# A two-block transformer in one program: layer-norm statistics as one number per token instead of a broadcast tile

## The chip, the cores and the metric

One core of one Trainium2 chip runs the program. The metric is the device time of one execution in microseconds, here the median of three runs. One more execution was taken with the hardware profiler; all rows below are of that one.

## The reference, cut to what matters

Two transformer blocks of width 1024 run one after the other over 256 tokens (272 with 16 meta tokens in part of the second): latent attention and gated linear attention, convolutional feed-forwards with a gated embedding, a short convolution, a forgetting attention, four SwiGLU feed-forwards. Around each mixer and feed-forward stands a layer norm of the residual sum, ten in all; inside the first attention an RMS norm stands over two groups of channels (512 and 256).

```
def layer_norm(x, g, b):
    mu = mean(x, -1)
    var = mean(square(x - mu), -1)
    return (x - mu) * rsqrt(var + EPS) * g + b

def rms_norm(x, g):
    return x * rsqrt(mean(square(x), -1) + EPS) * g

x = layer_norm(ALPHA * x + mixer(x), ...)     # four of ten
x = layer_norm(ALPHA * x + ffn(x), ...)       # six of ten
c_q, c_kv = rms_norm(c_q, q_norm), rms_norm(c_kv, kv_norm)
```

## The kernel before

**Layout.** An activation of 1024 channels lies as eight tiles, n = 0 to 7, of 128 channels (the partitions) by 256 or 272 tokens (the columns). So the mean over the channels of a token runs across partitions and tiles.

**The stream.** All weights come as 557 units of 128x1024 f32 in the order of use, into seven slots. SyncE loads unit u when unit u-7 is used up. ScalarE (ACT) copies a unit, rounded to fp32r, to `w_hi` (`hi`, L361), VectorE (DVE) subtracts it from the unit for `w_lo` (`lo`, L780), both four units ahead of the product (`hi_next`, `lo_next`). Activations are split in the same way (`a_hi`, `a_lo`). Each product is three matmuls, w_hi by x_hi, w_hi by x_lo, w_lo by x_hi (`three`, L1229 to L1231), so a unit is 24 matmuls, and TensorE (PE) takes a unit when its `w_lo` is there. The PSUM banks 0 to 3 go round with the units; 6 and 7 hold the sums of the norms.

**A layer norm.** DVE adds a product's PSUM result to ALPHA x (`residual`, L796) tile by tile; ACT squares each tile of y (`squares`, L376). GpSimd (POOL) adds tiles 0 to 5 of y and of the squares into acc1 and acc2 (`sums`, L759). PE multiplies 128x128 ones as the stationary operand by acc1, acc2 and tiles 6 and 7 (`stats`, L1273, L1277), so that the sum over channels stands on all 128 partitions for each token; an f32 product stands as two records. It then runs 24 products of ones by ones into bank 5 (`keep_busy`, L1240). ACT loads the Sqrt table (L383), makes mean² (L394) and the mean (L395); DVE the variance (L802, L804); ACT the root (L397); DVE the reciprocal of 128x256 (L814). Tile by tile DVE subtracts the mean (`less_mean`, L808) and multiplies (L818), ACT makes x (L400) and a_hi (L404), DVE a_lo (L824). All three queues run in the order written. The next product's `opening` takes three units at once, k by k, as each a_lo comes.

**The inner RMS norm** (from L541): ACT copies and squares six tiles of the first product, PE sums them by ones (L1414), DVE and ACT make the reciprocal root for two groups, and DVE and ACT make b_hi and b_lo (L1040, L550, L1044); PE waits for four tiles of b_lo and starts.

**Where it stands.** The norms follow the first attention (`mla`), the convolutional feed-forwards `ffn0` and `ffn1`, the gated linear attention (`gla`), `ffn2`, `conv`, `ffn3`, `ffn4`, the forgetting attention (`att`) and `ffn5`, whose output is the result. After ffn0 and ffn1 two units of an embedding's projection (`project`) stand around the sums, and the embedding (L481 to L494, L950 to L956) follows the next product with a Sigmoid. In mixers and feed-forwards ACT and DVE do the splits of later units in turn with squares and residuals, in a written order.

## Time and profile before

| | |
|---|---|
| median of three runs (lowest, highest) | 1892.37 us (1892.29, 1892.68) |
| the profiled execution, its span | 1894.09 us, 1892.2 us |
| PE busy, records | 1832.4 us (97%), 14488 |
| DVE busy | 1153.0 us (61%) |
| ACT busy | 987.6 us (52%) |
| POOL busy | 107.9 us (6%) |
| read from memory, mean rate | 294.57 MB, 156 GB/s |

A busy time is the sum over an engine's instructions, each with the line of the kernel that issued it; the span runs from the first to the last instruction, and what lies between it and the execution's own time is outside the program. The chain of waits goes back from the last instruction, at each step to what released it. A bracket at the end of a line names the idle time ahead of an instruction and what ended it. The granted clock is the share of TensorE's full clock.

### The profile page before, as it was taken

Reading aid. Unit: us, or ns where it says so; the run is one execution under the profiler, and the core shown is the slowest. Engines: PE = TensorE matmul, PEld = TensorE weight load, DVE = VectorE, ACT = ScalarE, POOL = GpSimd, SP = SyncE. Lnnn points to the kernel's source line nnn. Section 1 sums busy time; section 2 is a strip of 40 time slices with the busy share of each in tenths; the row PEclk is TensorE's granted clock in tenths of the full one; section 3 lists DMA queues with packets and bytes.
Section 4 is the critical chain, followed back from the end, with each engine's and each line's share of the span. In section 5 each row is a group of like instructions: output and inputs, shape, how many; then the busy total and the mean of one; then the engine's idle time right before and its main releaser. Section 6 shows DMA issues by size and latency. Waiting matters only on the chain.

```text
span 1892.2 us, 33523 instructions
## 1 busy us (share of the span) xinstructions
PE 1832.4 (97%) x14488; PEld 1788.0 (94%) x14488; DVE 1153.0 (61%) x1778; ACT 987.6 (52%) x1564; POOL 107.9 (6%) x112
## 2 busy tenths in 40 slices
PE   8998999999999999999999999999999999899997
PEld 8888999998889999999999999999999999899997
DVE  6555798656457986565555766554545555665554
ACT  5555676556436765554444446443554444665443
POOL 0001100010012001000010020001000001020001
PEclk9999999999999999999999999999999999999999
DMA  5332465545414555455554544555444554235552
GB/s 193 112 101 94 158 189 184 186 145 177 147 46 169 184 188 187 150 177 176 171 177 139 174 144 162 173 178 175 138 150 157 187 186 161 90 113 197 182 188 90
DMA packets 85044, 297.80 MB, mean 157 GB/s; under 512 B 10496, under 2 KB 13440, under 8 KB 84896
## 3 DMA queue, kind: packets, MB, share of 16 engines
q1 hardware_dynamic: 82400, 294.16, 46.6%
q8 instruction: 114, 1.87, 0.4%
q10 hardware_dynamic: 2496, 1.49, 0.3%
q14 instruction: 34, 0.28, 0.0%
HBM read 294.57 MB, written 1.05 MB: 156 GB/s over the span
## 4 chain that ended last, share of the span: by engine, by line
PE 85%; DVE 7%; ACT 4%; POOL 1%; issue 1%; DMA 1%; ACTq 0%; SPq 0%; DVEq 0%; POOLq 0%
PE ps L1229 27%; PE ps L1231 27%; PE ps L1230 27%; POOL acc L759 1%; DVE w_lo L780 1%; ACT w_hi L361 1%; DVE var L814 1%; ACT x L400 1%; DMA raw<-stream 1%; ACT a_hi L404 1%; PE ps L1277 0%; PE ps L1401 0%; DVE y L808 0%; PE ps L1626 0%; ACT L383 0%
## 5 line engine op out<-in xcount | busy, mean ns | idle before, releaser
L780 DVE TENSOR_TENSOR w_lo<-raw,w_hi 128x1024 fp32r<-128x1024 f32 x557 | 691.4, 1249 | 428.8 <-ACT w_hi L361 302.4
L1229 PE MATMUL ps<-a_hi,w_hi 128*128 128x256 f32 (+1 forms) x2336 | 665.9, 285 | 13.9 <-DVE a_lo L824 7.0
L361 ACT ACTIVATE w_hi<-raw 128x1024 fp32r<-128x1024 f32 x557 | 581.0, 1051 | 184.4 <-DMA raw<-stream 161.3
L1231 PE MATMUL ps<-a_hi,w_lo 128*128 128x256 f32 (+1 forms) x2336 | 663.9, 284 | 0.0
L1230 PE MATMUL ps<-a_lo,w_hi 128*128 128x256 f32 (+1 forms) x2336 | 663.2, 284 | 0.0
L1229 PEld LDWEIGHTS ps<-a_hi,w_hi 128*128 128x128 f32 x2336 | 442.9, 190 | 19.3 <-issue 11.3
L1231 PEld LDWEIGHTS ps<-a_hi,w_lo 128*128 128x128 f32 x2336 | 443.0, 190 | 0.0
L1230 PEld LDWEIGHTS ps<-a_lo,w_hi 128*128 128x128 f32 x2336 | 441.2, 189 | 0.2
L1229 PE MATMUL ps<-h_hi,w_hi 128*128 128x256 f32 (+1 forms) x1376 | 390.5, 284 | 5.1 <-DVE h_lo L1144 2.3
L1231 PE MATMUL ps<-h_hi,w_lo 128*128 128x256 f32 (+1 forms) x1376 | 390.0, 283 | 0.0
L1230 PE MATMUL ps<-h_lo,w_hi 128*128 128x256 f32 (+1 forms) x1376 | 389.4, 283 | 0.0
L1229 PEld LDWEIGHTS ps<-h_hi,w_hi 128*128 128x128 f32 x1376 | 259.5, 189 | 6.6 <-issue 2.2
L1230 PEld LDWEIGHTS ps<-h_lo,w_hi 128*128 128x128 f32 x1376 | 259.7, 189 | 0.1
L1231 PEld LDWEIGHTS ps<-h_hi,w_lo 128*128 128x128 f32 x1376 | 259.7, 189 | 0.0
L1229 PE MATMUL ps<-b_hi,w_hi 128*128 128x272 f32 (+1 forms) x616 | 179.5, 291 | 7.1 <-DVE b_lo L1044 2.9
L1231 PE MATMUL ps<-b_hi,w_lo 128*128 128x272 f32 (+1 forms) x616 | 177.0, 287 | 0.0
L1230 PE MATMUL ps<-b_lo,w_hi 128*128 128x272 f32 (+1 forms) x616 | 176.6, 287 | 0.0
L459 ACT ACTIVATE h_hi<-tmp 128x256 fp32r<-128x256 f32 (+1 forms) x132 | 55.8, 423 | 202.9 <-DVE tmp L906 173.0
L1229 PEld LDWEIGHTS ps<-b_hi,w_hi 128*128 128x128 f32 x616 | 117.4, 191 | 9.9 <-issue 5.6
L1230 PEld LDWEIGHTS ps<-b_lo,w_hi 128*128 128x128 f32 x616 | 117.4, 191 | 0.6 <-issue 0.5
L1231 PEld LDWEIGHTS ps<-b_hi,w_lo 128*128 128x128 f32 x616 | 117.3, 190 | 0.0
L376 ACT ACTIVATE work<-y 128x256 f32<-128x256 f32 (+1 forms) x80 | 33.2, 422 | 132.9 <-DVE y L796 129.1
(229 smaller groups left out, 1562.2 us busy)
## 6 DMA issues: line engine op xcount, KB each, us to landing
raw<-stream SPq DMA_DIRECT2D x557, 512.0 KB, 3.4
x<-xT SPq DMA_DIRECT2D x1, 1024.0 KB, 6.9
out<-x SPq DMA_DIRECT2D x8, 128.0 KB, 1.7
work<-pT ACTq DMA_DIRECT2D x2, 256.0 KB, 2.7
par<-params ACTq DMA_DIRECT2D x1, 283.5 KB, 4.5
tmp<-causal ACTq DMA_DIRECT2D x1, 208.0 KB, 2.4
con<-consts ACTq DMA_DIRECT2D x1, 194.5 KB, 6.2
tmp<-pos ACTq DMA_DIRECT2D x1, 128.0 KB, 14.9
```

The costliest lines, as they stand in the source:

```text
L361: nc.scalar.activation(w_hi[:, u % SLOTS, :], raw[:, u % SLOTS, :], ACT.Copy).then_inc(w_hi_ready, 1)
L376: nc.scalar.activation(sq[:, n, cols], y[:, n, cols], ACT.Square).then_inc(sq_ready, 1)
L400: nc.scalar.activation(x[:, n, cols], y[:, n, cols], ACT.Identity, scale=pcol("ln_g", KD * k + n), bias=pcol("ln_b", KD * k + n)).then_inc ...
L404: nc.scalar.activation(a_hi[:, n, cols], y[:, n, cols], ACT.Identity, scale=pcol("ln_g", KD * k + n), bias=pcol("ln_b", KD * k + n)).then_ ...
L459: nc.scalar.activation(h_hi[:, bass.ds(j, 1), cw], f_h[:, jb:jb + 1, 0:n_cols], ACT.Copy).then_inc(h_hi_ready, 1)
L759: ins = nc.gpsimd.tensor_tensor(acc[:, cw], first, src[:, n, cw], ALU.add)
L780: nc.vector.tensor_tensor(w_lo[:, u % SLOTS, :], raw[:, u % SLOTS, :], w_hi[:, u % SLOTS, :].bitcast(F32), ALU.subtract).then_inc(w_lo_rea ...
L814: link(nc.vector.reciprocal(var[:, cw], var[:, cw]))
L1229: nc.tensor.matmul(dst, wh, xh, start=first, stop=False, skip_group_check=True)
L1230: nc.tensor.matmul(dst, wh, xl, start=False, stop=False, skip_group_check=True)
L1231: return nc.tensor.matmul(dst, wl, xh, start=False, stop=last, skip_group_check=True)
```

## The change

y and the squares become the stationary operand and one column of ones the moving one, so that a sum is one number for each token, tokens on the partitions, two blocks of 128 (or three of 96 that overlap by 8, for 272). Mean, variance, root and reciprocal are taken on those few columns. A second matmul with the row as a broadcast stationary operand and the identity moving (`spread`) brings mean and reciprocal root back to all partitions in PSUM, from where DVE reads them. DVE makes x of tile 0, so ACT begins with a_hi. POOL adds seven tiles (eight in ffn0 and ffn1), and the RMS norm's squares too. `keep_busy` goes from 24 to 3 and 6 (2 and 6 in the RMS norm, 12 to 0 around the embedding's projection, whose second unit is cut in two halves around the spreads). The RMS norm's reader waits tile by tile. The splits of the last units ahead of a norm move ahead of the last residuals and squares; the tables of Sqrt and Sigmoid are loaded earlier; the convolutional feed-forward closes with two units and not three. The SyncE count for the output follows, and the semaphores are named anew.

```diff
+def token_blocks(cw):
+    if cw.start:
+        return [(META, P), (META + P, P)]
+    return [(0, 96), (88, 96), (176, 96)]
...
+        row_mean = cols[:, 20:23]
+        row_var = cols[:, 24:27]
+        row_c = cols[:, 28:32]
...
# ScalarE: layer_norm, the closing of the feed-forward, the inner RMS norm
-            def layer_norm(k, cols):
-                n_cols = cols.stop - cols.start
-                warm(ACT.Sqrt)
-                act.wait_ge(stats_ready, k + 1)
-                nc.scalar.activation(var[:, cols], ps[:, 6, 0:n_cols], ACT.Square, scale=1.0 / D).then_inc(meansq_ready, 1)
-                nc.scalar.activation(mu[:, cols], ps[:, 6, 0:n_cols], ACT.Copy, scale=1.0 / D).then_inc(mean_ready, 1)
+            def layer_norm(k, cw, after=None):
+                blocks, rows = len(token_blocks(cw)), token_blocks(cw)[0][1]
                 act.wait_ge(var_ready, k + 1)
-                nc.scalar.activation(var[:, cols], var[:, cols], ACT.Sqrt).then_inc(std_ready, 1)
+                nc.scalar.activation(row_var[0:rows, 0:blocks], row_var[0:rows, 0:blocks], ACT.Sqrt).then_inc(std_ready, 1)
+                if after is not None:
+                    hi_next(after)
...
+                    if k == 9 or n >= 1:
+                        nc.scalar.activation(x[:, n, cw], y[:, n, cw], ACT.Identity, scale=pcol("ln_g", KD * k + n),
+                                             bias=pcol("ln_b", KD * k + n)).then_inc(x_ready, 1)
...
-                for half in range(2):
-                    last = BASE[f"down{f}"] + 11 * half + 10
-                    each_unit(f"down{f}", down, 10, 11 * half)
-                    squares(LN[f"ffn{f}"], range(4 * half, 4 * half + 4), cw)
+                k = LN[f"ffn{f}"]
+                last = BASE[f"down{f}"] + 21
+                each_unit(f"down{f}", down, 10)
+                squares(k, range(4), cw)
+                hi_next(BASE[f"down{f}"] + 10)
+                each_unit(f"down{f}", down, 10, 11)
+                if conv:
                     hi_next(last)
+                squares(k, (4, 5), cw)
+                hi_next(last + 1 if conv else last)
+                squares(k, (6, 7), cw)
             def projected(l, i):
...
+            warm(ACT.Sqrt)
             u = BASE["mla_in"]
             for n in range(7):
...
-            nc.scalar.activation(c_rstd, c_rstd, ACT.Sqrt).then_inc(c_std, 1)
+            nc.scalar.activation(row_c, row_c, ACT.Sqrt).then_inc(c_std, 1)
...
# GpSimd
+            for acc, first, last in ((acc1, 0, 4), (acc2, 4, 6)):
+                for n in range(first + 1, last):
+                    pool.wait_ge(c_copied, 2 * n + 2)
+                    before = c_sq[:, first, :] if n == first + 1 else acc[:, TOK]
+                    ins = nc.gpsimd.tensor_tensor(acc[:, TOK], before, c_sq[:, n, :], ALU.add)
+                    ins.then_inc(c_pooled if n == last - 1 else pool_step, 1)
+                    if n < last - 1:
+                        steps[0] += 1
+                        pool.wait_ge(pool_step, steps[0])
...
-                sums(k, 6, cols_of[name])
+                sums(k, pooled_of[name], cols_of[name])
...
# VectorE: layer_norm, closings, the inner RMS norm
-                dve.wait_ge(meansq_ready, k + 1)
-                link(nc.vector.scalar_tensor_tensor(var[:, cw], ps[:, 7, 0:n_cols], 1.0 / D, var[:, cw],
-                                                    ALU.mult, ALU.subtract))
-                nc.vector.tensor_scalar(var[:, cw], var[:, cw], 0.0, EPS, ALU.max, ALU.add).then_inc(var_ready, 1)
+                blocks, rows = len(token_blocks(cw)), token_blocks(cw)[0][1]
+                mean, spread = row_mean[0:rows, 0:blocks], row_var[0:rows, 0:blocks]
+                dve.wait_ge(stats_ready, k + 1)
+                nc.vector.tensor_scalar(mean, ps[0:rows, 6, 0:blocks], 1.0 / D, None, ALU.mult).then_inc(mean_ready, 1)
+                dve.wait_ge(mean_ready, k + 1)
+                link(nc.vector.tensor_tensor(spread, mean, mean, ALU.mult))
+                link(nc.vector.scalar_tensor_tensor(spread, ps[0:rows, 6, 4:4 + blocks], 1.0 / D, spread, ALU.mult, ALU.subtract))
+                nc.vector.tensor_scalar(spread, spread, 0.0, EPS, ALU.max, ALU.add).then_inc(var_ready, 1)
                 def less_mean(n):
                     steps[0] += 1
-                    nc.vector.tensor_tensor(y[:, n, cw], y[:, n, cw], mu[:, cw], ALU.subtract).then_inc(dve_step, 1)
-                dve.wait_ge(mean_ready, k + 1)
-                less_mean(0)
-                less_mean(1)
+                    nc.vector.tensor_tensor(y[:, n, cw], y[:, n, cw], ps[:, 7, 0:n_cols], ALU.subtract).then_inc(dve_step, 1)
+                    return steps[0]
+                dve.wait_ge(mean_spread, k + 1)
+                lessened = [less_mean(0)]
                 dve.wait_ge(std_ready, k + 1)
-                link(nc.vector.reciprocal(var[:, cw], var[:, cw]))
+                nc.vector.reciprocal(spread, spread).then_inc(rstd_ready, 1)
+                lessened += [less_mean(1), less_mean(2)]
+                dve.wait_ge(rstd_spread, k + 1)
+                made = 0
                 for n in range(KD + 1):
                     if n < KD:
-                        dve.wait_ge(dve_step, steps[0] - min(1, KD - 1 - n))
-                        nc.vector.tensor_tensor(y[:, n, cw], y[:, n, cw], var[:, cw], ALU.mult).then_inc(normed, 1)
-                    if n + 2 < KD:
-                        less_mean(n + 2)
+                        dve.wait_ge(dve_step, lessened[n])
+                        nc.vector.tensor_tensor(y[:, n, cw], y[:, n, cw], ps[:, 6, 0:n_cols], ALU.mult).then_inc(normed, 1)
+                    if n == 0 and k < 9:
+                        dve.wait_ge(normed, KD * k + n + 1)
+                        steps[0] += 1
+                        made = steps[0]
+                        nc.vector.tensor_scalar(x[:, n, cw], y[:, n, cw], pcol("ln_g", KD * k + n), pcol("ln_b", KD * k + n),
+                                                ALU.mult, ALU.add).then_inc(dve_step, 1)
+                    if n + 3 < KD:
+                        lessened.append(less_mean(n + 3))
                     if n >= 1 and k < 9:
                         m = n - 1
                         dve.wait_ge(x_hi_ready, X_SPLIT[split] + m + 1)
+                        if m == 0:
+                            dve.wait_ge(dve_step, made)
...
+                    if half and conv:
+                        lo_next(last)
                     for n in range(4):
                         if n < 3:
                             dve.wait_ge(down_tile, 6 * f + 3 * half + n + 1)
                         else:
+                            if half:
+                                lo_next(last + 1 if conv else last)
                             dve.wait_ge(unit_done, last + 1)
                         residual(LN[f"ffn{f}"], 4 * half + n, 4 * (1 - half) + n, cw)
-                    lo_next(last)
+                    if half == 0:
+                        lo_next(last)
             def head_mask(t):
...
+                        ahead = i >= 5
+                        for back in reversed(range(per)):
+                            if ahead:
+                                lo_next(u - back)
                         dve.wait_ge(unit_done, u + 1)
                         residual(k, i // per, (u - per + 1) % BANKS, cw)
                         for back in reversed(range(per)):
-                            if i - back >= early:
+                            if i - back >= early and not ahead:
...
+            nc.vector.tensor_scalar(row_c[:, 0:2], ps[:, 6, 0:2], 1.0 / 512, EPS, ALU.mult, ALU.add).then_inc(c_var, 1)
+            nc.vector.tensor_scalar(row_c[:, 2:4], ps[:, 6, 2:4], 1.0 / 256, EPS, ALU.mult, ALU.add).then_inc(c_var, 1)
...
+            nc.vector.reciprocal(row_c, row_c).then_inc(c_rstd, 1)
+            dve.wait_ge(c_spread, 1)
...
# TensorE
+            def sums(k, cw, pooled):
+                blocks = token_blocks(cw)
+                rows = blocks[0][1]
+                def column(at_col, src, first=False, last=False):
+                    for j, (at, _) in enumerate(blocks):
+                        ins = nc.tensor.matmul(ps[0:rows, 6, at_col + j:at_col + j + 1], src[:, at:at + rows], ones[:, 0:1],
+                                               start=first and j == 0, stop=last, skip_group_check=True)
+                    return ins
+                pe.wait_ge(sums_ready, 2 * k + 1)
+                ins = column(0, acc1, True, pooled == KD)
+                for n in range(pooled, KD):
+                    pe.wait_ge(y_ready, KD * k + n + 1)
+                    column(0, y[:, n, :], False, n == KD - 1)
                 pe.wait_ge(sums_ready, 2 * k + 2)
-                for bank, acc in ((6, acc1), (7, acc2)):
-                    nc.tensor.matmul(ps[:, bank, 0:n_cols], ones[:, :], acc[:, cw], start=True, stop=False, skip_group_check=True)
+                ins = column(4, acc2, False, pooled == KD)
                 for n in range(pooled, KD):
-                    for bank, src, ready in ((6, y, y_ready), (7, sq, sq_ready)):
-                        pe.wait_ge(ready, KD * k + n + 1)
-                        ins = nc.tensor.matmul(ps[:, bank, 0:n_cols], ones[:, :], src[:, n, cw], start=False,
-                                               stop=n == KD - 1, skip_group_check=True)
+                    pe.wait_ge(sq_ready, KD * k + n + 1)
+                    ins = column(4, sq[:, n, :], False, n == KD - 1)
                 ins.then_inc(stats_ready, 1)
-                keep_busy(busy)
+            def spread(k, cw, bank, row, ready, done):
+                blocks = token_blocks(cw)
+                rows = blocks[0][1]
+                pe.wait_ge(ready, k + 1)
+                for j, (at, _) in enumerate(blocks):
+                    ins = nc.tensor.matmul(ps[:, bank, at - cw.start:at - cw.start + rows],
+                                           row[0:rows, j:j + 1].to_broadcast([rows, P]), ident[0:rows, 0:rows],
+                                           start=True, stop=True, skip_group_check=True)
+                ins.then_inc(done, 1)
+            def stats(k, cw):
+                sums(k, cw, 7)
+                spread(k, cw, 7, row_mean, mean_ready, mean_spread)
+                keep_busy(3)
+                spread(k, cw, 6, row_var, rstd_ready, rstd_spread)
+                keep_busy(6)
...
+            for at, acc in ((0, acc1), (2, acc2)):
+                pe.wait_ge(c_pooled, at // 2 + 1)
+                for b, (tokens, _) in enumerate(token_blocks(TOK)):
+                    ins = nc.tensor.matmul(ps[:, 6, at + b:at + b + 1], acc[:, tokens:tokens + P], ones[:, 0:1],
+                                           start=at == 0 and b == 0, stop=True, skip_group_check=True)
...
-            keep_busy(24)
+            keep_busy(2)
+            pe.wait_ge(c_rstd, 1)
+            for j in range(4):
+                ins = nc.tensor.matmul(ps[:, 6, j * P:(j + 1) * P], row_c[:, j:j + 1].to_broadcast([P, P]), ident,
+                                       start=True, stop=True, skip_group_check=True)
+            ins.then_inc(c_spread, 1)
+            keep_busy(6)
...
+            project(0, 0, (0, 1, 2, 3))
+            sums(LN["ffn0"], TOK, 8)
+            project(0, 1, (0, 1))
+            spread(LN["ffn0"], TOK, 7, row_mean, mean_ready, mean_spread)
+            spread(LN["ffn0"], TOK, 6, row_var, rstd_ready, rstd_spread)
+            project(0, 1, (2, 3))
```

## Rows read from the trace of the kernel before

**Rows 1.** The chain that ended last, its shares by engine.

```profile
PE 85%; DVE 7%; ACT 4%; POOL 1%; issue 1%; DMA 1%; ACTq 0%; SPq 0%; DVEq 0%; POOLq 0%
```

**Rows 2.** Windows: length, busy PE PEld DVE ACT POOL (records), clock, DMA, GB/s.

```profile
34.40:45.80 11.40, 8.49 (x64) 7.93 (x63) 9.21 (x16) 5.24 (x9) 0.00 (x0) 0.96 0.16 49
45.80:51.70 5.90, 5.90 (x27) 5.90 (x28) 2.70 (x7) 2.34 (x5) 0.00 (x0) 0.50 0.00 0
...
210.03:218.35 8.32, 7.95 (x61) 7.47 (x60) 7.74 (x14) 4.67 (x10) 0.00 (x0) 1.00 0.21 65
...
408.34:417.65 9.31, 8.26 (x62) 7.79 (x61) 6.72 (x13) 6.16 (x12) 0.00 (x0) 1.00 0.50 175
430.00:441.00 11.00, 11.00 (x95) 11.00 (x94) 10.83 (x20) 8.82 (x16) 0.00 (x0) 1.00 0.70 224
...
583.07:592.58 9.51, 8.22 (x62) 7.75 (x61) 6.96 (x13) 3.29 (x9) 0.86 (x2) 1.00 0.18 58
...
1016.89:1026.09 9.20, 8.11 (x61) 7.47 (x60) 6.95 (x13) 5.59 (x11) 0.00 (x0) 1.00 0.46 162
...
1125.60:1134.97 9.37, 8.38 (x61) 7.74 (x61) 6.86 (x13) 3.37 (x9) 0.34 (x1) 1.00 0.16 58
...
1598.40:1607.34 8.94, 7.95 (x60) 7.47 (x60) 6.70 (x13) 5.49 (x11) 0.00 (x0) 1.00 0.45 166
...
1681.95:1691.03 9.08, 8.22 (x62) 7.75 (x61) 6.61 (x13) 4.68 (x10) 0.44 (x1) 1.00 0.18 65
...
1878.35:1892.20 13.85, 2.58 (x12) 1.92 (x11) 8.26 (x20) 7.67 (x14) 0.00 (x0) 0.73 0.22 76
```

**Rows 3.** Timeline behind attention: start us, us, engine line operation, [idle before <-releaser].

```profile
210.07 0.42 DVE L796 SCALAR_TENSOR_TENSOR y<-x,ps 128x256 f32<-128x256 f32 x1 [2.96 <-PE ps L1231]
...
210.96 1.28 ACT L383 ACT_TABLE_LOAD   x1
...
212.66 0.38 ACT L394 ACTIVATE var<-ps 128x256 f32<-128x256 f32 x1 [0.21 <-PE ps L1277]
...
214.41 1.75 DVE L814 RECIPROCAL var<-var 128x256 f32<-128x256 f32 x1
216.19 0.43 DVE L818 TENSOR_TENSOR y<-y,var 128x256 f32<-128x256 f32 x1
...
217.78 0.42 DVE L824 TENSOR_TENSOR a_lo<-x,a_hi 128x256 fp32r<-128x256 f32 x1 [0.15 <-ACT a_hi L404]
```

**Rows 4.** Chain and timeline: the nearest small operations, in order of time.

```profile
86.16 0.16 DVE L860 RECIPROCAL cols<-cols 128x2 f32<-128x2 f32 x1
...
212.46 5.52 PE L1240 MATMUL ps<-ones 128*128 128x128 f32 x48
...
475.19 1.68 PE ps L1546 x16
```

**Rows 5.** Lines by form: a VectorE operation that reads PSUM | busy, mean ns | idle.

```profile
L1051 DVE TENSOR_TENSOR y<-ps,tmp 128x256 f32<-128x256 f32 x1 | 0.4, 417 | 0.0
```

**Rows 6.** Timeline and chain: unit 4 of attention's first product.

```profile
24.44 1.23 DVE L780 TENSOR_TENSOR w_lo<-raw,w_hi 128x1024 fp32r<-128x1024 f32 x1 [0.17 <-ACT w_hi L361]
...
25.97 0.13 PE ps L1229
```

**Rows 7.** Timeline around ffn0's norm: POOL's last add, a wait in the embedding.

```profile
404.16 0.74 POOL L759 TENSOR_TENSOR acc<-acc,work 128x256 f32<-128x256 f32 x1
...
427.20 0.39 PE L1229 MATMUL ps<-a_hi,w_hi 128*128 128x256 f32 x1 [0.87 <-DVE w_lo L780]
```

**Rows 8.** Timeline of POOL ahead of the gated attention's norm.

```profile
575.68 1.72 POOL L759 TENSOR_TENSOR acc<-acc,work 128x256 f32<-128x256 f32 x1
...
583.21 0.73 POOL L759 TENSOR_TENSOR acc<-acc,work 128x256 f32<-128x256 f32 x1
```

**Rows 9.** Timeline and window: products behind a short idle.

```profile
556.69 0.36 PE L1229 MATMUL ps<-h_hi,w_hi 128*128 128x256 f32 x1 [2.00 <-DVE h_lo L1144]
...
557.00:558.00 1.00, 1.00 (x7) 1.00 (x6) 1.00 (x4) 0.02 (x1) 0.00 (x0) 0.50 0.00 0
```

More of the change, by code:

```diff
@@ L328, in build @@
         cols_of = {name: slice(0, T) if name in ("ffn2", "conv", "ffn3") else TOK for name in LN}
+        pooled_of = {name: 8 if name in ("ffn0", "ffn1") else 7 for name in LN}
         def each_unit(phase, body, n=None, first=0):
@@ L509, in plain @@
                     hi_next(BASE[phase] + i)
-                for i in range(dict(PHASES)[phase]):
-                    if i >= early:
+                last = dict(PHASES)[phase] - 1
+                for i in range(last + 1):
+                    if early <= i < last or i == last and per > 1:
                         hi_next(BASE[phase] + i)
+                    if i == last - 1 and per == 1:
+                        hi_next(BASE[phase] + last)
                     if i % per == per - 1:
@@ L535, in _ @@
             act.wait_ge(zeroed, 2)
+            warm(ACT.Sqrt)
             u = BASE["mla_in"]
@@ L578, in _ @@
                 attention(8 * half, 8, 8 * half, 128, 256, sm_m, pt_m)
+            warm(ACT.Sqrt)
             plain("mla_o", LN["mla"], TOK, 2)
@@ L584, in _ @@
             projected(0, 0)
[L585 removed]
+            layer_norm(LN["ffn0"], TOK, BASE["proj0"] + 1)
             projected(0, 1)
@@ L1429, in _ @@
                         for k in range(4):
+                            if half == 0 and i == 0 and q == 0:
+                                pe.wait_ge(c_split, k + 1)
                             ins = three(ps[:, u % BANKS, q * SEQ:(q + 1) * SEQ], *tile(u, 4 * q + k),
@@ L1494, in mla_o @@
                 pe.wait_ge(w_lo_ready, u + 1)
+                if second == 0 and j >= 2:
+                    pe.wait_ge(y_ready, KD * LN["mla"] + j - 1)
                 for k in range(8):
@@ L1602, in _ @@
             ffn(1, a_hi, a_lo, "ln2")
-            project(1, 0)
-            stats(LN["ffn1"], TOK, 6, 0)
-            project(1, 1)
-            keep_busy(12, (BASE["gate1"] + 3) % BANKS)
+            project(1, 0, (0, 1, 2, 3))
+            sums(LN["ffn1"], TOK, 8)
+            project(1, 1, (0, 1))
+            spread(LN["ffn1"], TOK, 7, row_mean, mean_ready, mean_spread)
+            spread(LN["ffn1"], TOK, 6, row_var, rstd_ready, rstd_spread)
+            project(1, 1, (2, 3))
             stream_product("gate1", TOK, a_hi, a_lo, "ln3")
@@ L1724, in _ @@
                 ins.then_inc(unit_done, 1)
-            stats(LN["att"], TOK, 6)
+            stats(LN["att"], TOK)
             ffn(5, a_hi, a_lo, "ln8")
-            stats(LN["ffn5"], TOK, 6, 0)
+            stats(LN["ffn5"], TOK)
 def _tiles(w):
```

88 lines of the change are left out of this document (39 added, 49 removed).

## The prediction

> **What bounds the kernel now.** I read the chain of waits by engine first [rows 1]: TensorE (PE) holds 85% of it, so the kernel is a row of products, and little is to be won outside the places where PE stops. The windows view comes second, cut at those places [rows 2]. Each line is one normalisation: from the end of the last product ahead of it to the first product behind it. The reader is to see that PE looks busy there (7.95 of 8.32 us behind the first attention), yet with 61 records, where 11.00 us of steady products hold 95: these are sums by ones and 48 dummy products, and nothing of the model moves. Ten such stretches (ffn1's and ffn3's repeat ffn0's 9.31 and ffn2's 9.20 within 0.05), with the RMS norm inside attention at 11.40, are the change's only ground, some 100 us. The third view is the timeline of one gap, for what it is made of [rows 3]: behind attention the last product ends at 210.03, the sums are read at 212.66 (part A, 2.63), and the next product starts at 218.35 (part B, 5.69). B holds a reciprocal of 1.75 over 128x256 values, of which each row repeats the same 256 numbers.
>
> **A gap with 256 tokens.** Part A loses the wide sums and gains columns. A column of ones against a 128x128 stationary block is two records of f32, two blocks to a tile: four records. No row shows that form; the nearest are 16 small products in 1.68 (0.105 each) and the dummies, 5.52 for 48 (0.115) [rows 4]. From below it could cost the moving column alone, near nothing; from above, a steady product's 0.116 a record plus a load not hidden, double. I take 0.105, so 0.42 a tile. Behind the last product stand the residual (0.42 [rows 3]), columns of y7, of the second pooled tile and of the last square in series, and 0.24 of handoffs (the last sum to its reader took 0.21 [rows 3]): 0.42 + 3 x 0.42 + 0.24 = 1.92. The last square lies beside the first two.
>
> Part B loses the wide square, copy, variance, Sqrt and reciprocal. It gains four VectorE (DVE) operations on 128x2 numbers; a reciprocal of that shape takes 0.16 [rows 4], with its handoff I take 0.20, so 0.80, and a ScalarE (ACT) root, for which no row of two columns stands: 0.38 for 256 [rows 3] is the upper end, and I take 0.2: the root is done 1.06 after the sums. One less_mean stands ahead of the reciprocal in DVE's queue; that puts the reciprocal's end near 1.40. The spread of rstd is four records, 0.46, with its drain: the first mult starts at 2.09. In the old gap it starts 3.53 behind the sums (212.66 to 216.19 [rows 3]). From there the order matters: DVE now has mult, x of tile 0, less_mean, mult, less_mean (0.44 + 0.28 + 3 x 0.34) ahead of a_lo(0), which starts 1.74 behind the mult, and 0.43 + 0.14 later PE starts: 2.31 against the old 2.16, where ACT made x and a_hi in series. So B is 2.09 + 2.31 = 4.40 and the gap 6.32, **-2.0** against 8.32. What is late next is DVE's queue, no longer ACT. With 272 tokens there are three blocks, six records to a column and a spread: A 2.57, B 4.84.
>
> The mults and subtracts now read PSUM. Row L1051, a tensor_tensor with a PSUM operand of the same shape, takes 417 ns [rows 5], and L818 without one 430 [rows 3]: no difference, so I cost it at nothing. The Trainium skill (VectorE: DVE Perf Modes, "The TRN2 errata — SBUF-src ops pay a fixed extra latency per instruction") gives an operation from PSUM 62 more fixed cycles at 0.96 GHz. By it, five operations on the path would give an estimated 0.3 us a gap and the sum 3 us less; the rows are against it.
>
> **The other gaps, in order of time.** *The RMS norm in attention*: the old stretch ends with a first product at 45.80 at half clock, and by 51.70 there are 27 products [rows 2]. The new ACT queue loads the Sqrt table ahead of the first copy; that is 1.28 (the load in the first gap [rows 3]) and a spare operation on the engine whose w_hi the splitting DVE waits for. w_lo of unit 4 ends at 25.67, and PE starts that unit at 25.97 [rows 6], so there is 0.3 of slack, and I expect PE to lose 1.35. mla_in's end moves from 34.40 to 35.8. Eight column records and drain to 36.85; DVE, root, reciprocal to 37.7; eight spread records to 38.85; mult, b_hi, b_lo to a first product at 40.35. Then DVE paces k by k (0.73 each) for 12 products until 42.95, and 15 products at 0.116 end at 44.7 where the old count stood at 51.7: **-7.0**. Without the stall -8.7 (unit 4 may be covered), with the clock at half -4.6 (spreads +0.92, 15 products +1.5).
>
> *ffn0 and ffn1*: PE does a projection unit inside the gap. POOL now pools all eight tiles: its last add, which ended at 404.90 (404.16 + 0.74 [rows 7]), comes after four more adds and behind a w_lo that DVE now does ahead of the last residuals: about 411.25. PE, through with its first projection unit at 408.34, waits for it. Against that the old gap's reader waited for a Sqrt load anyway, the projection's second half now lies beside the normalisation, and the embedding's wait of 0.87 for a w_lo at 427.20 [rows 7] goes since that w_lo is done earlier. I take **-0.6** each; from -2.2 (the sums hidden) to +1.0 (POOL later still).
>
> *gla*: POOL is the last to arrive in the old gap, its add ends at 583.94, 0.87 behind the last product [rows 8]. The new one adds one more tile, two adds: 0.87 + 2 x 0.73 + two columns 0.84 + 0.19 = 3.36, and 4.40 = 7.76 against 9.51: **-1.75**. *att* is alike with 0.43: 7.4 against 9.08, **-1.7**. *conv* by the same sum with 272 tokens is 8.15 of 9.37, but there a w_lo is moved next to POOL's adds, of which one may take 1.72 and not 0.73 [rows 8]: 8.95, **-0.4**. *ffn2, ffn3*: 2.57 + 4.84 + 0.45 for one add half slowed by the moved w_lo, 7.86 against 9.20: **-1.35** each. *ffn4*: 8.94 is the first gap and 0.6 of the same later sums, so 6.92: **-2.0**. *ffn5* (the last, 13.85, no product behind it): A -0.7, the first mult 3.53 to 2.09, and DVE's run with no a_lo shorter by 0.35: **-2.5**.
>
> Table loads moved ahead of the down products, and splits moved ahead of residuals, I cost at nothing outside the gaps: ACT and DVE are busy 8.8 and 10.8 of 11.00 us only in the embedding's stretch [rows 2], and elsewhere the four units split ahead cover a load of 1.3. If that cover is gone, each costs up to 1.3.
>
> **Sum.** -7.0 - 2.0 - 1.2 - 1.75 - 1.7 - 0.4 - 2.7 - 2.0 - 2.5 = -21.3 us. It is made against the profiled execution's 1894.09 (span 1892.2, 1.9 outside it), so 1872.8 for that; against the median 1892.37 of the runs it gives **1871**.
>
> **Rivals.** *B, the clock falls inside the gaps.* The dummies go from 48 records to 18, and PE waits more than it works. For it: after an idle of 2.00 at 556.69 the granted clock is 0.50 over seven products [rows 9], and it is 0.50 behind the RMS norm [rows 2]. Against it: the new gap is two us shorter, and its three waits are each below 1.5. A fall doubles the spreads (0.46) and costs the first products 0.1 each: 0.5 to 2.0, say 1.3 in eight gaps, 10 us: 1881. The Trainium skill (TensorE: Matmul & The Clock Gate, "What's actually happening") has the throttled state as the default and activity as what releases it; that speaks for B, and the half clock in rows 9 agrees.
>
> *C, POOL's sums are the bound.* One more tile each, and the splits put beside them: if two adds cost 1.72 for 0.73 [rows 8], 2.0 in seven gaps, 14 us: 1885. The Trainium skill (SBUF — State Buffer, "Who interferes with whom") says that DVE with two SBUF inputs contends with a reading GpSimd; the 1.72 beside 0.73 agrees. Against it: in four gaps POOL has its tiles long before. B and C together: 1889 to 1895, no change.
>
> *D, slower.* The clock falls in each of nine gaps and stays at half as behind the old RMS norm, 27 products at 0.218 and not 0.116 [rows 2]: 2.8, with 1.4 in the chain: 4.2 each, 38 us, against 21 won: 1909. It decides from 21.3 / 9 = 2.4 us a gap. Against it: of the old gaps only the longest, the RMS norm's, shows a clock that stays down.
>
> *E, the change doesn't do what it says*: the gap is set by the next units' splits and the stream, so that only the RMS norm and the last gap gain: 1883. *F*: no stall at unit 4 and POOL undisturbed, 1862.
>
> **Numbers.** Forecast 52%, B 23, C 9, B with C 5, D 5, E 3, F 3. The forecast's own range is 1865 to 1877; F's upper part, B, and most of C are wanted for 8 in 10: 1864 to 1885. A measurement of this kernel can tell about 0.2% (3.8 us) from no change: faster 0.90 (all but B with C and D), the same 0.05, slower 0.05.
>
> **What would show it.** In the new profile each gap's window should read 6.3 (mla), 6.9 (ffn4), 7.4 to 7.9 (att, gla, ffn2, ffn3) with the granted clock at 1.00; four column records 0.4 long; the first mult about 2.1 behind the sums; a first product released by DVE's a_lo, not by ACT; unit 4 of mla_in late by 1.35; POOL's last add near 411 in ffn0. Clocks of 0.5 to 0.8 in the gaps mean B or D, PE waiting for a pooled tile in mla, ffn2 or ffn4 means C, a first product released by w_lo E. Above 1885 or below 1864 the prediction is wrong.

## The result, and the profile of the changed kernel

The changed kernel takes 1889.93 us (median of 14 runs, 1884.92 to 1896.20) against 1892.45 (14 runs, 1890.15 to 1894.21): a ratio of 0.9984, 95% interval 0.9976 to 0.9991. It is 2.5 us faster, and 21 were forecast; the time lies above the predicted 1864 to 1885. The profiled execution took 1887.29 us, 6.8 less than that of before. Runs of the changed kernel lie 11 us apart, those of before 4.

First the share of busy time on the profile's page. TensorE has 128 records less and VectorE works 14 us less, as meant; POOL has 28 instructions and 22 us more.

```profile
PE 1823.4 (97%) x14360; PEld 1779.5 (94%) x14360; DVE 1138.8 (60%) x1806; ACT 974.7 (52%) x1536; POOL 130.3 (7%) x140
```

Then the windows of the norms, the same places as [rows 2]: the RMS norm, the stretch behind it, mla, ffn0, gla, ffn1, ffn2, conv, ffn3, ffn4, att, ffn5. Columns as there; the one after POOL is the granted clock.

```profile
37.41:41.70 4.29, 4.06 (x35) 3.84 (x34) 1.91 (x8) 1.40 (x4) 0.00 (x0) 1.00 0.41 129
41.70:47.60 5.90, 5.64 (x41) 5.04 (x42) 5.19 (x13) 4.67 (x9) 0.00 (x0) 1.00 0.13 32
204.66:211.83 7.17, 6.67 (x44) 6.34 (x42) 4.52 (x16) 2.00 (x5) 0.00 (x0) 0.76 0.25 73
401.99:411.70 9.71, 7.48 (x41) 7.02 (x41) 4.11 (x15) 3.62 (x7) 2.12 (x4) 0.70 0.26 85
576.23:586.81 10.58, 8.02 (x43) 7.85 (x43) 5.29 (x17) 2.00 (x5) 2.85 (x3) 0.68 0.16 52
777.04:785.48 8.44, 5.30 (x42) 4.85 (x41) 4.10 (x15) 3.62 (x7) 2.04 (x3) 1.00 0.25 91
1009.50:1017.59 8.09, 7.59 (x54) 7.23 (x55) 4.66 (x16) 2.05 (x5) 0.72 (x2) 0.79 0.50 182
1117.10:1129.96 12.86, 10.48 (x55) 10.23 (x55) 5.96 (x18) 2.48 (x6) 2.37 (x3) 0.60 0.12 42
1329.29:1336.69 7.40, 5.99 (x54) 5.64 (x55) 4.66 (x16) 2.06 (x5) 0.72 (x2) 1.00 0.60 198
1591.54:1601.48 9.94, 8.18 (x43) 7.93 (x43) 4.52 (x16) 2.00 (x5) 1.78 (x3) 0.66 0.39 149
1675.22:1685.89 10.67, 8.01 (x43) 7.84 (x43) 5.39 (x17) 1.99 (x5) 2.96 (x3) 0.68 0.18 57
1873.10:1885.30 12.20, 6.87 (x44) 6.29 (x42) 6.61 (x22) 5.20 (x10) 0.52 (x1) 0.80 0.26 87
```

Two columns tell the story. In the nine old gaps with a product behind them the clock is 1.00 ([rows 2]; ffn1 and ffn3, not shown there, too); here it is 0.60 to 0.79 in seven of these nine. It is not this one execution alone: the mean clock over the span is 0.980 to 0.987 in the 14 runs of the changed kernel, and 0.992 to 0.997 in the 54 of the kernel before that were timed beside the experiments. And POOL, idle in most of the old gaps, works 1.8 to 3.0 us inside gla, conv, ffn4 and att, the four that grew most, by 1.0 to 3.5 us.

The timeline of the gap behind attention, where POOL is not late (start, length, engine, operation, and in brackets the idle ahead of it and what ended it), answers to [rows 3]:

```profile
205.18 0.60 PE L1340 MATMUL ps<-ones,y 128*128 128x1 f32 x4 [0.17 <-DVE y L836]
...
206.71 0.16 DVE L844 TENSOR_SCALAR cols<-ps 128x2 f32<-128x2 f32 x1 [1.59 <-PE ps L1340]
206.93 0.71 PE L1362 MATMUL ps<-con,cols 128*128 128x128 f32 x4 [0.25 <-DVE cols L844]
...
208.33 1.11 PE L1362 MATMUL ps<-con,cols 128*128 128x128 f32 x4
...
209.49 0.42 DVE L865 TENSOR_TENSOR y<-y,ps 128x256 f32<-128x256 f32 x1 [0.67 <-PE ps L1362]
...
211.26 0.42 DVE L879 TENSOR_TENSOR a_lo<-x,a_hi 128x256 fp32r<-128x256 f32 x1
```

The parts are as forecast, but for one: the second spread takes 1.11 where the first, of the same four records, took 0.71. The clock falls between them.

The timelines of the gaps of gla and conv, POOL, VectorE and TensorE:

```profile
575.98 1.70 POOL L789 TENSOR_TENSOR acc<-acc,work 128x256 f32<-128x256 f32 x1
...
578.44 0.72 POOL L789 TENSOR_TENSOR acc<-acc,work 128x256 f32<-128x256 f32 x1
...
578.54 0.61 PE L1340 MATMUL ps<-ones,acc 128*128 128x1 f32 x4 [2.31 <-POOL acc L789]
579.90 0.92 PE L1340 MATMUL ps<-ones,work 128*128 128x1 f32 x4
...
1117.06 1.43 DVE L820 TENSOR_TENSOR w_lo<-raw,w_hi 128x1024 fp32r<-128x1024 f32 x1
1118.42 0.42 DVE L836 SCALAR_TENSOR_TENSOR y<-x,ps 128x272 f32<-128x272 f32 x1
...
1119.17 1.04 PE L1340 MATMUL ps<-ones,acc 128*96 128x1 f32 x6 [2.07 <-POOL acc L789]
```

In gla POOL is through at 579.16, 2.93 behind the last product (576.23). TensorE has waited 2.31 for acc1, which is done 0.7 before that; all four groups of columns then stand behind this wait, and the last of them is already slowed (0.92 for 0.61). In conv the moved w_lo stands ahead of the last residual and makes it 1.32 late; the columns take 1.04 a group where the ones of ffn3, at full clock, take about 0.65.

### The profile page after: what moved, and what is told of

Its sections match the earlier page's. It is cut to its first block, busy times and chain, and to the rows that moved or that the text cites. A ratio compares the mean times of both kernels' runs of the same rounds, so it can differ in the third digit from the quotient of the medians.

```text
span 1885.3 us, 33325 instructions
## 1 busy us (share of the span) xinstructions
PE 1823.4 (97%) x14360; PEld 1779.5 (94%) x14360; DVE 1138.8 (60%) x1806; ACT 974.7 (52%) x1536; POOL 130.3 (7%) x140
## 4 chain that ended last, share of the span: by engine, by line
PE 86%; DVE 6%; ACT 3%; POOL 2%; issue 1%; DMA 1%; ACTq 0%; POOLq 0%; DVEq 0%
PE ps L1294 27%; PE ps L1296 26%; PE ps L1295 26%; POOL acc L789 2%; DVE w_lo L820 1%; PE ps L1340 1%; PE ps L1362 1%; PE ps L1305 1%; ACT w_hi L374 1%; DMA icol<-pos 1%; DMA raw<-stream 1%; PE ps L1494 0%; PE ps L1732 0%; PE ps L1676 0%; DVE tmp L890 0%
## 5 line engine op out<-in xcount | busy, mean ns | idle before, releaser
L789 POOL TENSOR_TENSOR acc<-y 128x256 f32<-128x256 f32 (+1 forms) x10 | 7.9, 788 | 1417.8 <-ACT work L389 1417.8
```

Source lines behind the costliest of these rows:

```text
L789: ins = nc.gpsimd.tensor_tensor(acc[:, cw], first, src[:, n, cw], ALU.add)
```

## The experiments

Each was timed in up to five rounds beside the kernel before; its ratio to that stands with its interval. The first theory is that one-column sums let the clock fall; the rival, that POOL comes late and TensorE's idle does it. Each kernel has one trace, of one of its runs.

**POOL's part alone.**

```diff
-pooled_of = 8 in ffn0, ffn1; 7 elsewhere
+pooled_of = 6 in ffn0, ffn1, gla, conv, att; 7 elsewhere
 # sums(): tiles that POOL leaves come ahead of acc1, acc2
+if pooled == 6:
+    for n in (6, 7):
+        column(0, y[:, n, :], n == 6); column(4, sq[:, n, :])
 # att: the splits stand behind the last residuals and squares again
```

> The changed kernel with POOL's part alone undone where it was late: in ffn0, ffn1, gla, conv and att POOL adds six tiles (not eight or seven), TensorE sums tiles 6 and 7 first, while it would wait; att's splits stand behind its residuals. One moving column, the Sqrt load ahead of the first copy and the mixers' moved splits stay. If POOL's lateness is the largest part of what is missing, this alone gives 8 to 10 us against the changed kernel's 1889.9: about 1880.5, with gla, conv and att at 8.5 to 10.5. If the clock of the one-column sums is the larger part and falls all the same, 3 to 4 us: about 1886.

Measured 1881.19 (0.9941, 0.9927 to 0.9955): 8.7 us below the changed kernel. So POOL's part, which here takes in ffn0, ffn1 and att's splits, is the largest of the single ones. But the windows of gla and att, with no wait for POOL left in them, keep a clock of 0.66 and 0.78:

```profile
575.52:585.54 10.02, 8.96 (x51) 8.63 (x50) 5.31 (x17) 2.00 (x5) 1.47 (x1) 0.66 0.15 53
...
1672.70:1680.42 7.72, 7.47 (x51) 7.17 (x50) 5.69 (x17) 2.00 (x5) 0.56 (x1) 0.78 0.23 72
```

The mean clock of its five runs is 0.984 to 0.988, hardly above the changed kernel's. The rival is right on the time and wrong that the clock comes back with the idle gone.

**The width of the sums alone.**

```diff
-nc.tensor.matmul(ps[0:rows, 6, at_col + j:at_col + j + 1], src[:, at:at + rows], ones[:, 0:1], ...)
+nc.tensor.matmul(ps[0:rows, 6, 64 * (at_col + j):64 * (at_col + j + 1)], src[:, at:at + rows], ones[:, 0:64], ...)
```

> The changed kernel with one edit: the moving operand of the layer norms' column sums is 64 columns of ones, not one (the same number stands 64 times; VectorE reads one of them). The count of instructions, the waits and POOL's work stay. Theory 1 (the clock): the granted clock falls to half in the gaps because the sums move one column a record, and that is most of the 14 us missing. Then with 64 columns the clock stays at full: gap behind attention 7.16 to about 6.4, gla 10.58 to 9.0, conv 12.86 to 10.3, ffn4 9.94 to 8.2, att 10.67 to 9.1; in all some 9 us, about 1881. Theory 2 (POOL): TensorE's idle of 1.2 to 2.4 us before the sums, where it waits for POOL, is what the clock follows; it stays here, so gla, conv, ffn4 and att keep their half clock, and only the gaps without that idle (mla, ffn2) gain: 2 us, about 1888.

Measured 1884.87 (0.9959, 0.9947 to 0.9971), 5.1 less, between the two. The windows of mla, gla, conv, ffn4 and att:

```profile
203.00:209.71 6.71, 5.30 (x43) 4.75 (x42) 4.52 (x16) 2.00 (x5) 0.00 (x0) 1.00 0.22 78
577.48:587.32 9.84, 6.80 (x43) 6.49 (x43) 5.31 (x17) 1.99 (x5) 2.87 (x3) 0.83 0.16 57
1119.33:1132.09 12.76, 10.38 (x56) 10.07 (x55) 6.04 (x18) 2.49 (x6) 2.44 (x3) 0.60 0.13 45
1593.84:1601.55 7.71, 5.36 (x44) 4.95 (x43) 4.53 (x16) 2.00 (x5) 1.61 (x3) 1.00 0.51 189
1676.44:1685.34 8.90, 5.35 (x42) 4.94 (x43) 5.25 (x17) 1.99 (x5) 2.81 (x3) 1.00 0.19 64
```

With 64 columns the clock holds at about the same count of records, even in ffn4 and att, where TensorE waits for POOL nearly as long as before (1.06 and 2.27 us for 1.24 and 2.40). In gla and conv, with waits of 2.32 and 2.13, it does not: 0.83 and 0.60.

**Both, and the width taken back.** The first of two kernels has every gain found: 64 columns, POOL's part as above, the Sqrt load moved (below), the splits of the mixers and of att behind their residuals again. The second is the same but for `ones[:, 0:1]`.

> The fastest kernel so far (64 moving columns, Sqrt behind the third unit, the mixers' splits behind their residuals, six pooled tiles and TensorE's own tiles first in ffn0 and ffn1; 1877.2), and in gla, conv and att too POOL adds six tiles and TensorE sums tiles 6 and 7 first; att's splits stand behind its residuals again. If POOL's lateness (TensorE idle before the sums) is what lets the clock fall in these three, they come to 7.3 to 8.2 from 10.12, 10.93 and 9.93 with the granted clock at full: 6 to 8 us less, about 1870.5. If the two column groups more (0.9 each) eat what POOL's two adds less (1.4) give, and the clock falls as before, 1876 to 1877.

> The same kernel with one moving column instead of 64. Theory 1 (the one-column sums themselves let the clock fall): it falls in the gaps of mla, ffn2, ffn3, ffn4 and others although TensorE hardly waits for POOL any more, and the time is 4 to 6 us above the kernel with 64 columns. Theory 2 (only the idle lets it fall): the clock holds, and the two kernels differ by less than 1.5 us.

Measured 1869.44 (0.9881, 0.9867 to 0.9894) and 1874.84 (0.9913, 0.9900 to 0.9926). This is the cleanest pair: one edit, 5.4 us by the medians. The mean clock is 0.995 to 0.996 in the four runs of the first and 0.986 to 0.990 in the five of the second. The trace of the second is of its longest run (1880.26), so its windows show more than 5.4. Windows of mla, gla, conv, ffn4 and att, first with 64 columns, then with one:

```profile
202.00:210.25 8.25, 6.75 (x44) 6.31 (x42) 6.70 (x18) 2.00 (x5) 0.00 (x0) 0.79 0.20 64
573.16:580.43 7.27, 5.98 (x52) 5.57 (x50) 5.66 (x17) 2.00 (x5) 0.47 (x1) 1.00 0.23 72
1109.83:1118.01 8.18, 6.83 (x67) 6.42 (x65) 5.80 (x17) 2.06 (x5) 0.06 (x1) 1.00 0.18 70
1579.67:1587.35 7.68, 5.35 (x42) 4.94 (x43) 4.52 (x16) 2.00 (x5) 1.59 (x3) 1.00 0.54 199
1661.25:1668.51 7.26, 5.97 (x50) 5.56 (x50) 5.65 (x17) 2.00 (x5) 0.43 (x1) 1.00 0.27 73
```

```profile
201.51:208.75 7.24, 5.19 (x43) 4.75 (x42) 6.70 (x18) 2.00 (x5) 0.00 (x0) 1.00 0.22 76
573.23:582.09 8.86, 8.61 (x52) 8.44 (x50) 5.66 (x17) 2.00 (x5) 0.47 (x1) 0.62 0.17 59
1112.49:1122.95 10.46, 9.64 (x68) 9.40 (x66) 5.80 (x17) 2.06 (x5) 0.07 (x1) 0.67 0.17 55
1585.24:1594.01 8.77, 6.74 (x42) 6.50 (x43) 4.51 (x16) 1.99 (x5) 1.77 (x3) 0.81 0.46 173
1669.04:1678.21 9.17, 8.90 (x49) 8.62 (x50) 6.10 (x18) 2.39 (x6) 0.93 (x1) 0.63 0.19 63
```

In gla, with one column, TensorE is busy 8.61 of 8.86 us by the row, and the clock is 0.62; with 64 it is busy 5.98 of 7.27 at 1.00. The busy share of a row does not tell the reader what clock stands beside it. Both first forecasts came (1870.5; 4 to 6 us between the two), but for mla, which goes the other way: 1.00 with one column, 0.79 with 64; no run explains that. With 64 columns the gaps come near the forecast: 7.27 for 7.76 in gla, 8.18 for 8.95 in conv, 7.26 for 7.4 in att. In part that is chance, as this kernel pools fewer tiles and orders the splits otherwise: in gla the sums are read 2.66 behind the last product where 3.36 was forecast, and the next product starts 4.61 behind that for 4.40.

**Dummies, in the kernel before.**

```diff
-def stats(k, cw, pooled, busy=24):
+def stats(k, cw, pooled, busy=9):
```

> The kernel before the change with one edit: 9 dummy products behind the sums and not 24 (in the eight norms that had them), the number that the changed kernel has. If the 48 dummy records are what held the clock in the old gaps, it now falls in most of them at some point between the sums and the next product, and the first products behind run at half: 1 to 2.5 us in each, 8 to 16 in all, about 1902. If the wide sums alone hold it, the time stays within 2 us of 1892.

Measured 1905.95 (1.0074, 1.0061 to 1.0088): slower by 14 us. The gap of ffn2 and the six microseconds behind it, then the same six in the kernel before the change:

```profile
1018.24:1027.44 9.20, 4.76 (x31) 4.12 (x30) 6.96 (x13) 5.59 (x11) 0.00 (x0) 0.96 0.48 161
1027.44:1033.44 6.00, 6.00 (x26) 6.00 (x27) 5.61 (x16) 6.00 (x13) 0.00 (x0) 0.50 0.00 0
```

```profile
1026.09:1032.09 6.00, 6.00 (x48) 6.00 (x49) 5.61 (x16) 6.00 (x12) 0.00 (x0) 1.00 0.01 3
```

The gap is 9.20 as in [rows 2]; behind it 26 records run in 6.00 us where 48 did. So the dummies carried the clock, and a gap of VectorE and ScalarE work pays behind it, at the products. In the changed kernel the price is paid inside, as its columns and spreads are TensorE's.

**Dummies ahead of the sums, in the changed kernel.**

```diff
 def stats(k, cw):
+    pe.wait_ge(y_ready, KD * k + 6); keep_busy(5)
     sums(k, cw, 7)
```

> The changed kernel with one addition: five dummy products (ten records of 128 columns, 1.15 us at full clock) ahead of the sums of the eight gaps outside the embeddings, where TensorE otherwise waits for POOL (1.24 to 2.40 in gla, conv, ffn4, att) or for the last residual. The sums keep their one column and POOL stays late. Theory 1 (the one-column sums let the clock fall): the dummies run just ahead of the sums; the clock still falls in the gaps whose sums and spreads last longest, and the mla and ffn2 gaps grow by the dummies, some 0.7 each: about 1889 to 1891. Theory 2 (the idle before the sums lets it fall): with the idle filled the clock holds in gla, ffn4 and att, and their gaps shrink by 1 to 1.7 each, mla, ffn2 and ffn3 grow by 0.7: about 1886.

Measured 1889.98 (0.9982, 0.9973 to 0.9992), no change. In its windows mla, where TensorE did not wait for POOL, is 8.68 with the clock at 0.80; gla, where the dummies lie in the wait, has 1.00 and 8.88:

```profile
204.62:213.30 8.68, 7.59 (x52) 7.34 (x52) 4.52 (x16) 1.99 (x5) 0.00 (x0) 0.80 0.18 64
580.33:589.21 8.88, 6.41 (x54) 5.87 (x52) 5.29 (x17) 2.00 (x5) 2.84 (x3) 1.00 0.17 60
```

gla alone answers as the rival said. ffn4 and att, where it wanted the clock to hold, show 0.79 and 0.83, and ffn3, at 1.00 in the changed kernel's trace, 0.66. The gains and losses cancel.

**Fewer tiles pooled, everywhere but in the embeddings.** POOL adds six tiles, TensorE takes acc1, acc2, y6, its square, y7, its square in that order.

> The changed kernel with POOL adding six tiles as before the change (eight in ffn0 and ffn1 as in the change), and the columns in the order acc1, acc2, y6, squares of 6, y7, squares of 7, so that two column groups and not three stand behind the last residual. One moving column stays. Theory 2 (POOL late): TensorE's wait for POOL (2.31 in gla, 2.07 in conv, 1.24 in ffn4, 2.40 in att) falls below 1 (conv keeps 1.3, as its last residual is late behind a w_lo), and with the idle gone the clock holds: gla, att, ffn4 to 6.5 to 7.5, in all 12 us, about 1878. Theory 1 (clock by the one-column sums): the waits go, the half clock stays in most gaps: 0.45 in eight gaps and the waits' 5 us, less what half clock keeps: about 1883.

Measured 1886.35 (0.9975, 0.9964 to 0.9985), 3.6 less by the medians, but the interval overlaps the changed kernel's; neither number came. The trace is of its longest run (1892.06). TensorE's wait for POOL is 0.83 in gla, 0.38 in att and gone in conv and ffn4, and the clock is still 0.65 to 0.80 in all seven gaps outside the embeddings: with the idle gone it does not come back. The gap behind attention shows a second cost: six groups of columns (two in the first line) stand in a row behind the last product, where the change has four. Those ahead of y7 are not hidden, as TensorE takes them in order, after all products.

```profile
204.57 0.95 PE L1340 MATMUL ps<-ones,acc 128*128 128x1 f32 x8
205.38 0.58 PE L1340 MATMUL ps<-ones,y 128*128 128x1 f32 x4
...
206.72 0.58 PE L1340 MATMUL ps<-ones,work 128*128 128x1 f32 x4
```

So a seventh pooled tile seems right where POOL is in time, and wrong where it is late; no run changes that number alone. With 64 columns added the kernel had

> Both edits: 64 moving columns, POOL adds six tiles, two column groups behind the last residual. If the clock and POOL's lateness are two causes that feed each other, together they bring the gaps near the forecast: mla 6.0, ffn2 and ffn3 7.0, gla and att 6.5 to 7, ffn4 6.2, conv 9; some 15 us, about 1874.5. If one of them is the only cause, the time is that of the better of the two single edits, within 2 us.

and took 1881.72 (0.9940, 0.9928 to 0.9952): 8.2 below the changed kernel, where the two edits alone gave 5.1 and 3.6. Neither text came: the two losses add, and do not feed each other in the time.

**The Sqrt load of the RMS norm.**

```diff
-warm(ACT.Sqrt)            # ahead of the copies of mla_in
 for n in range(7):
     ...
+    if n == 2: warm(ACT.Sqrt)
```

> The changed kernel with one edit: the Sqrt table of the RMS norm is loaded behind the copies of mla_in's third unit, not ahead of the first copy. If the load ahead of the first copy is what stops TensorE for 3.31 us before unit 4 (w_lo of unit 4 ends 1.4 later than before the change), the wait falls to about 1.9 and, with a shorter idle, fewer products run at half clock behind it: 1.5 to 3 us less, about 1887.5. If the splits of units 4 to 6 are late anyway (the load only moves to a place where it delays the next w_hi), the wait moves to a later unit and the time stays at 1889 to 1890.

Measured 1886.46 (0.9970, 0.9959 to 0.9981), 3.5 less by the medians; the intervals overlap a little. The trace is of its longest run (1889.11). Timelines of unit 4 in the changed kernel, and its first product in this one:

```profile
22.92 1.28 ACT L396 ACT_TABLE_LOAD   x1
...
25.92 1.22 DVE L820 TENSOR_TENSOR w_lo<-raw,w_hi 128x1024 fp32r<-128x1024 f32 x1 [1.67 <-ACT w_hi L374]
27.20 0.58 PE L1294 MATMUL ps<-a_hi,w_hi 128*128 128x256 f32 x1 [3.31 <-DVE w_lo L820]
```

```profile
25.54 0.38 PE L1295 MATMUL ps<-a_hi,w_hi 128*128 128x256 f32 x1 [0.72 <-DVE w_lo L821]
```

In the changed kernel the products behind the stall run at a clock of 0.59 (28 to 31 us); with the load moved it is 1.00, and the RMS norm's sums start at 34.12 and not at 37.25. With the load in place they start at 37.2 to 37.8 in five traces, and at 35.8 and 35.6 in the two (POOL's part alone, 64 columns alone) where TensorE waited 1.07 and 2.24 and the clock held; so what the load costs differs from run to run.

**The mixers' splits back behind their residuals.** `ahead = False` in VectorE's `plain`, ScalarE's order likewise.

> The changed kernel with one part undone: behind mixers (mla, gla, conv) the splits of the last units stand behind the last residuals and squares again. If the moved w_lo is what makes the last residual late (0.79 behind the last product in gla, 1.32 in conv) and slows POOL's adds beside it (1.60 to 1.75 for 0.73), then gla's gap falls from 10.58 to about 9 and conv's from 12.86 to about 10.5, mla's stays: 4 us less, about 1886. If the splits behind the residual now end late for the next product, or the adds are slowed all the same by another split, the gaps stay and the time is 1889 to 1891.

Measured 1888.40 (0.9985, 0.9975 to 0.9995): 1.5 less, within the scatter, so not settled. In its trace, of one of the longest of twelve runs (1893.89), conv's gap is shorter (11.50 for 12.86), gla's longer (11.39 for 10.58), each at a clock of 0.70 with POOL at work in it.

**Three edits, and the embeddings.** The kernel with 64 columns, the Sqrt load moved and the splits back, and that kernel with six pooled tiles in ffn0 and ffn1:

> Three edits together: 64 moving columns in the layer norms' sums (alone 1884.9), the RMS norm's Sqrt load behind the third unit's copies (alone 1886.5), and the splits behind the last residuals of the mixers again. If they are three separate losses, their gains against the changed kernel's 1889.9 add: 5.0 + 3.4 + 2 to 4, about 1878. If two of them are one loss seen twice (the clock that falls because of POOL's lateness), 1881 to 1883.

> As the kernel with three edits, and in ffn0 and ffn1 POOL adds six tiles, not eight; TensorE sums tiles 6 and 7 itself and ahead of the pooled ones, while it waits for POOL there (1.57 in ffn0). If POOL sets these two gaps, each loses POOL's last four adds less what TensorE adds: 1.2 to 1.6 each, some 2.5 us below the kernel with three edits, about 1875.5. If the embedding's chain of VectorE behind them sets the time anyway, no more than 0.5 below it.

Measured 1882.81 (0.9947, 0.9935 to 0.9959), less than the sum of the single gains, and 1877.22 (0.9919, 0.9906 to 0.9931). The medians differ by 5.6, and five of the first kernel's six runs lie above every run of the second. But its trace is of the sixth, 1878.30, only 1.1 above the other's 1877.22, and TensorE's wait behind the first projection unit of ffn0 and ffn1 is together some 0.5 shorter there. So what the embeddings alone gain, and where, is not settled. POOL's part in gla, conv and att (with att's splits put back) gives another 7.8, to 1869.44.

**The clock in all traces.** Seven kernels have one moving column: the changed one, those with POOL's part alone, dummies, fewer pooled tiles, the load moved, the splits back, and the narrow one of the pair. Five have 64. The table gives the granted clock of each gap, lowest to highest, and in how many traces it is below 1.00.

| gap | one column, of 7 traces | 64 columns, of 5 |
|---|---|---|
| ffn2 | 0.63 to 1.00, 6 below | 1.00, none |
| ffn3 | 0.63 to 1.00, 6 | 1.00, none |
| ffn4 | 0.66 to 0.81, 7 | 1.00, none |
| mla | 0.76 to 1.00, 6 | 0.79 to 1.00, 1 |
| att | 0.63 to 0.83, 7 | 0.83 to 1.00, 1 |
| conv | 0.60 to 0.84, 7 | 0.60 to 1.00, 3 |
| gla | 0.62 to 1.00, 6 | 0.67 to 1.00, 4 |

In ffn2, ffn3 and ffn4 the clock goes with the width of the sums, in ffn4 with a wait for POOL in the gap too. In gla and conv with 64 columns it is below 1.00 in the seven windows in which TensorE waits for POOL (1.0 to 2.3 us), and 1.00 in the three without such a wait.

## Why the prediction was wrong, step by step

**The steps that failed** are two terms of the sum. It takes the clock as 1.00 in every gap and puts its fall (rival B) at nothing; and part A of gla, conv, ffn4 and att has POOL's two more adds too cheap (rival C). The runs show in their place a clock of 0.60 to 0.79 in seven of nine gaps, of which 64 columns give back 5.1 to 5.4 us, and a lateness of POOL worth 8.7. In gla part A came to 4.63 for 3.36 and part B to 5.95 for 4.40; in conv to 6.03 for 4.11 and 6.83 for 4.84.

Two of the reasons given against B did not hold. "Its three waits are each below 1.5" was wrong where POOL is late (2.31, 2.07, 2.40), and the clock fell in mla and ffn2 too, where TensorE did not wait for POOL. "The new gap is two us shorter" left out that the dummies had carried the clock: taking 30 of those records out of the old kernel costs 14 us. B also priced the spreads and the first products, and not the columns, which TensorE runs itself as well.

B and C at once had 5%, at 1889 to 1895, and 1889.93 lies there. That is in part luck: the two edits give back some 14 us where this rival had 18 to 24, and what is missing lies at unit 4, outside it. The table holds the gaps in us, with the granted clock; its last column is the kernel of 1869.44.

| gap | forecast | changed kernel | 64 columns, POOL in time |
|---|---|---|---|
| RMS norm, from its last product | 4.55 | 4.29 (1.00) | 4.28 (1.00) |
| mla | 6.32 | 7.17 (0.76) | 8.25 (0.79) |
| gla | 7.76 | 10.58 (0.68) | 7.27 (1.00) |
| ffn2 | 7.86 | 8.09 (0.79) | 7.46 (1.00) |
| conv | 8.95 | 12.86 (0.60) | 8.18 (1.00) |
| ffn3 | 7.86 | 7.40 (1.00) | 7.46 (1.00) |
| ffn4 | 6.92 | 9.94 (0.66) | 7.68 (1.00) |
| att | 7.4 | 10.67 (0.68) | 7.26 (1.00) |

In mla the last column carries two costs. The splits put back make its sums be read late; in the three other traces with them back and the clock at 1.00 that comes to 0.5 (7.24 and 7.25 for 6.71). The other 1.0 is the clock. Where the clock held, the durations were right. Columns: 0.455 a group (205.18 to 206.09 for two) for 0.42. The first mult 2.27 behind the sums (gla, 64 columns) for 2.09, 2.78 in mla with the clock falling. From mult to product 2.34 for 2.31. The tiny VectorE operations 0.16 with 0.04 between, as taken. VectorE reading PSUM takes 0.42 at L865, where the same operation without took 0.43 [rows 3]. The rule of the Trainium skill (VectorE: DVE Perf Modes, "The TRN2 errata — SBUF-src ops pay a fixed extra latency per instruction") that was weighed, 62 more cycles for an operation from PSUM, does not show here.

**Part A was mis-sized at POOL.** gla was forecast with POOL through 2.33 behind the last product; it was 2.93, as two of its adds took 1.60 and 1.70 beside w_lo. And not two groups of columns but all four stood behind TensorE's wait. In ffn4, counted among the gaps where POOL has its tiles long before, the forecast took 0.6 for the later sums, and TensorE waited 1.24. The Trainium skill (SBUF — State Buffer, "Who interferes with whom") has VectorE with two SBUF inputs contend with POOL's reads; 1.70 beside a w_lo and 0.72 without, above, agree.

**The RMS norm** came to -5.7 at the 27th product for -7.0. The gap was right (4.29 for 4.55), and its products run at full clock. Unit 4 starts 1.23 later than before (27.20 for 25.97), and 1.35 was forecast. TensorE stood 3.31, but 2.1 of that is because in this execution the first units ran at full clock and came earlier. What the forecast missed is the clock behind the stall: the units there run at 0.59, and attention's first product ends 3.0 later (37.41 for 34.40) and not 1.4. Moving the load gave 3.5 us.

**ffn0 and ffn1** gave 0.5 and 1.8, from the last product ahead of each to the one ahead of the next gap, for 0.6 each; POOL set the gap as described (its last add ends at 404.18, TensorE had waited 1.57). **ffn5** gave 1.65 (13.85 to 12.20) for 2.5.

**What the sum was worth.** Against the changed kernel, POOL in time gives 8.7, the load moved 3.5, 64 columns 5.1 to 5.4. They come to 17.5 of the 18.9 that were missing, and the kernel with all of them and the splits back takes 1869.44. That this lies within 2 us of the forecast is in part luck, as it is another kernel than the forecast one. The losses add within the scatter: 64 columns give 5.1 with POOL late and 5.4 with POOL in time. Only the clock of a single gap, in gla and conv, needs both. The splits' share stays open, and so does why the clock of a given gap differs between traces with the same sums.

## What to carry to other kernels

When TensorE's filler work in a pause is thinned, read the granted clock of that pause and of the products behind it before and after, not the busy share, and try the new work in a wider form. Two rivals that do not exclude each other can both come, and here their losses add: give the sum of them a chance of its own, with a price worked out like the others. Giving POOL one more tile cost nothing where TensorE did not wait for its sums (mla, ffn2, ffn3), and did where it waited 1.24 to 2.40 us.

## What the runs showed of the hardware that was not expected

A gap with sums of one moving column can read as busy and still lose the clock: in one pair of kernels gla is 8.61 of 8.86 us busy at a mean clock of 0.62, and 5.98 of 7.27 at 1.00 with 64 columns, which take 0.61 a group for 0.58 at full clock. In ffn2, ffn3 and ffn4 the clock is below 1.00 in 19 of 21 windows with one column and in none of 15 with 64. The Trainium skill (TensorE: Matmul & The Clock Gate, "What's actually happening") has activity release the throttle, and the dummies of the kernel before (14 us) agree. The changed kernel's 14 runs lie 11 us apart and the fastest kernel's four 2.7; that the clock makes them differ is not shown, as five runs with POOL's part alone, where it falls too, lie 2.9 apart.
